# A hybrid attention layer on eight cores: the order of three joints, the engine of the high halves, and the last centring in two halves

**Trace summary.** How to read it: one execution, slowest core, us unless ns; L and a number is a source line. 1 busy time by engine, 2 the same in 40 slices (tenths; PEclk the granted TensorE clock), 3 DMA queues, 4 the chain that set the end, 5 groups by cost and what they waited for, 6 DMA issues and landing times.

```text
span 677.7 us, 9311 instructions; the slowest of 8 cores (675.3 to 677.7 us)
## 1 busy us (share of the span) xinstructions
PE 650.7 (96%) x3189; PEld 508.2 (75%) x3189; DVE 464.0 (68%) x852; ACT 362.3 (53%) x586; POOL 167.8 (25%) x396
## 2 busy tenths in 40 slices
PE   5999999989999999999999999989999999999995
PEld 4888788878989996666555666658778888888884
DVE  4967488886968668688869988466854545464446
ACT  4745476774477546888853434563344444444320
POOL 0058446570045233223321224421000000000001
PEclk9999999999999999999999999999999999999999
DMA  8943122263572139000000095004966445455101
GB/s 243 303 144 116 63 72 84 72 186 92 156 210 93 47 81 226 14 2 0 1 2 1 14 299 157 1 32 155 295 209 229 172 178 179 174 182 182 63 0 63
DMA packets 24607, 81.21 MB, mean 120 GB/s; under 512 B 3440, under 2 KB 11632, under 8 KB 19440
## 3 DMA queue, kind: packets, MB, share of 16 engines
q1 hardware_dynamic: 23440, 75.37, 34.8%
q0 software_dynamic: 1120, 5.24, 4.1%
HBM read 76.93 MB, written 1.05 MB: 115 GB/s over the span
## 4 chain that ended last, share of the span: by engine, by line
PE 49%; DVE 1%; issue 1%; POOL 1%; ACT 0%; POOLq 0%; DVEq 0%; ACTq 0%
PE bank L2059 16%; PE bank L2122 9%; PE bank L1598 7%; PE bank L2078 3%; PE bank L1574 3%; PE bank L1528 2%; PE bank L1558 2%; PE bank L1569 1%; PE bank L2051 1%; PE bank L2040 1%; PE bank L2054 1%; PE bank L1534 0%; PE bank L1596 0%; PE bank L1607 0%; POOL f_rinv L1339 0%
## 5 line engine op out<-in xcount | busy, mean ns | idle before, releaser
L2201 DVE TENSOR_TENSOR f_w_lo<-f_w_raw,f_w_hi 128x2048 fp32r<-128x2048 f32 x33 | 75.5, 2292 | 73.8 <-ACT f_w_hi L2152 73.8
L2152 ACT ACTIVATE f_w_hi<-f_w_raw 128x2048 fp32r<-128x2048 f32 x33 | 63.0, 1916 | 87.5 <-PE bank L2059 59.1
L1656 ACT ACTIVATE a_p<-bank 128x512 f32<-128x512 f32 (+3 forms) x140 | 64.3, 466 | 67.5 <-PE bank L1574 66.4
L509 PE MATMUL bank<-p_w_hi,p_x_hi 128*128 128x480 f32 (+1 forms) x256 | 97.4, 381 | 1.0 <-DVE p_x_lo L846 0.3
L509 PE MATMUL bank<-p_w_hi,p_x_lo 128*128 128x480 f32 (+1 forms) x256 | 95.4, 373 | 0.0
L509 PE MATMUL bank<-p_w_lo,p_x_hi 128*128 128x480 f32 (+1 forms) x256 | 95.3, 372 | 0.0
L1598 PE MATMUL bank<-a_p,v_all 128*65 128x512 f32 (+3 forms) x234 | 83.7, 441 | 0.0
L2059 PE MATMUL bank<-f_w_lo,f_h_hi 128*128 128x512 f32 x160 | 62.5, 391 | 0.0
L2059 PE MATMUL bank<-f_w_hi,f_h_hi 128*128 128x512 f32 x152 | 60.8, 400 | 0.0
L2059 PE MATMUL bank<-f_w_hi,f_h_lo 128*128 128x512 f32 x152 | 60.3, 397 | 0.0
L1558 PE MATMUL bank<-q_hh,k_t 128*128 128x512 f32 (+3 forms) x136 | 59.4, 437 | 0.7 <-ACT a_p L1656 0.6
(11 more groups left out here) (320 smaller groups left out, 1495.9 us busy)
## 6 DMA issues: line engine op xcount, KB each, us to landing
f_w_raw<-in_w_all SPq DMA_DIRECT2D x37, 1024.0 KB, 6.1
p_x_raw<-in_x_tiles SPq DMA_DIRECT2D x32, 512.0 KB, 4.2
q_w_raw<-in_w_q SPq DMA_DIRECT2D x6, 656.0 KB, 11.7
p_w_raw<-in_w_k SPq DMA_DIRECT2D x8, 240.0 KB, 16.8
p_w_raw<-in_w_v SPq DMA_DIRECT2D x8, 224.0 KB, 5.5
a_k<-k_t POOLq DMA_DIRECT2D x3, 512.0 KB, 11.5
a_k<-in_consts POOLq DMA_DIRECT2D x3, 512.0 KB, 13.6
q_x_raw<-in_xq_t SPq DMA_DIRECT2D x8, 128.0 KB, 7.9
```

The costliest lines, as they stand in the source:

```text
L509: mm = pe.matmul(z_ps[n % 2][:, 0:cols], x_slot(xs, n)[:, k], ws[:, k, 0:cols], start=(k == 0 and i == 0), stop=(k == KT - 1 and i == 2))
L1656: act.activation(p_t[:, s % P_RING, 0:w], ps_st[s % ST_BANKS][:, 0:w], ACT.Exp, scale=SCALE).then_inc(exp_done, 1)
L2152: act.activation(piece_hi(i), piece_raw(i), ACT.Copy).then_inc(w_hi_done, 1)
L2201: dve.tensor_tensor(piece_lo(i), piece_raw(i), piece_hi(i).bitcast(F32), ALU.subtract).then_inc(w_lo_done, 1)
```

**Timings so far.**

- median of the runs: 679.83 us
- the profiled execution's own time: 679.54 us
- its span, slowest core: 677.7 us (cores 675.3 to 677.7)
- granted TensorE clock, all cores: 0.996 to 0.998
- TensorE matmul busy: 650.7 us, 96%
- VectorE busy: 464.0 us, 68%
- ScalarE busy: 362.3 us, 53%
- GpSimd busy: 167.8 us, 25%

**Reference program.**

```python
def hybrid_layer(x, ...):
    (dq, dk, dv, iq, iw, ik, nq, kcm, vcm, ksl, vsl, kwn, vwn, ng) = split_columns(x @ w_in + b_in)
    ...                                    # rotary on queries and keys
    o_dsa = dsa_mixer(dq, dk, dv, iq, iw, ik)      # indexer, top 256 keys, softmax, P @ V
    o_nsa = nsa_mixer(nq, kc, vc, ksl, vsl, kwn, vwn, gates)   # compressed, selected, window
    mixed = jnp.concatenate([group_rms(o_dsa), group_rms(o_nsa)], axis=-1) * mix_gain
    h = layer_norm(ALPHA * x + mixed @ w_out, ln1_g, ln1_b)
    ffn = (jax.nn.silu(h @ w_gate) * (h @ w_up)) @ w_down
    return layer_norm(ALPHA * h + ffn, ln2_g, ln2_b)
```

**Modification.** The change has four parts. In the projections, `split_low` of tile 2 goes ahead of `low_x(5)`, and `split_low` of tile 14 ahead of one `add_index` and one `low_wv`. In the attention, the high halves of quad D10 are made by ScalarE, right behind the exponential of the same step, each engine with a semaphore of its own; D11 splits seven steps in place of five. The RMS factors, the scaling, the transposes of row tile 0 and what follows them go one to three steps later. In the last layer norm, the centring of a tile's 1024 columns is made in two operations of 512.

```diff
             if n > 4:
                 take(n - 1)
+            if n == 4:
+                split_low(n - 2)
             low_x(n + 1)
-            split_low(n - 2)
+            if n > 4:
+                split_low(n - 2)
...
         low_wv(1)
+        split_low(TILES - 2)
         add_index(mine[1])
         low_wv(2)
-        split_low(TILES - 2)
         low_wv(3)
...
-SPLIT_LAST = 5
+SPLIT_LAST = 7
...
-    w_at = {close + 4 + 2 * i: i for i in range(EARLY_PIECES)}
+    w_at = {close + 5 + 2 * i: i for i in range(EARLY_PIECES)}
...                                                        (GpSimd)
-            if s in plan.split:
+            if s in plan.split and steps[s][0] == len(quads) - 1:
                 high_p(s)
...
-            if s == close + 3:
+            if s == close + 4:
                 pool.memset(mix["power"][:, :], -0.5).then_inc(fixed_set, 1)
...                                                        (TensorE)
-                pe.wait_ge(p_hi_done, i + 1)
+                pe.wait_ge(p_hi_act if n < len(quads) - 1 else p_hi_pool, plan.split_no[s] + 1)
...
-            if s == close + 6:
+            if s == close + 9:
                 pe.wait_ge(scaled, len(EARLY_GROUPS))
...                                                        (ScalarE)
+        def high_p(s):
+            _, _, _, q0, q1 = steps[s]
+            w = 4 * (q1 - q0)
+            act.wait_ge(exp_done, s + 1)
+            act.activation(p_hi[:, s % P_RING, 0:w], p_t[:, s % P_RING, 0:w], ACT.Copy).then_inc(p_hi_act, 1)
...
             if s < S:
                 exponential(s)
+            if s in plan.split and steps[s][0] < len(quads) - 1:
+                high_p(s)
...
-            if s == close + 7:
+            if s == close + 10:
                 for half in range(2):
                     act.wait_ge(rows_turned, half + 1)
...                                                        (VectorE)
-            if s == close + 4:
+            if s == close + 6:
                 dve.wait_ge(gain_ld, 32)
...
-            if s == close + 7:
+            if s == close + 10:
                 for half in range(2):
                     dve.wait_ge(rows_hi, half + 1)
...
+        def centre_halves(n, dst, g):
+            own.settle()
+            dve.bn_aggr(aggr[:, n], stats[:, n].rearrange("p a s -> p (a s)")).then_inc(aggr_done, 1)
+            dve.wait_ge(aggr_done, n + 1)
+            for half in range(2):
+                cols = slice(half * HALF, (half + 1) * HALF)
+                dve.scalar_tensor_tensor(dst[:, cols], dst[:, cols], aggr[:, n, 0:1], mix[g][:, cols], ALU.subtract, ALU.mult).then_inc(centred, 1)
...
-            dve.wait_ge(centred, n + 1)
+            dve.wait_ge(centred, QT + 2 * T + half + 1)
             dve.wait_ge(rstd_done, n + 1)
...
-            centre(QT + T, x_in[:, T], "ln2_g")
+            centre_halves(QT + T, x_in[:, T], "ln2_g")
```

More of the change, by code:

```diff
@@ L1156, in __init__ @@
         self.split = {s: i for i, s in enumerate(s for s, (n, _, _, q0, q1) in enumerate(self.steps) if self.quads[n][:2] == ("D", QT - 1) and q1 - q0 >= SPLIT_FROM and (n < len(self.quads) - 1 or s < self.first[n] + SPLIT_LAST))}
+        self.split_no = {s: i - sum(t < self.first[n] for t in self.split) for s, i in self.split.items() for n in [self.steps[s][0]]}
         self.plain_last = max(self.last[n] for n, quad in enumerate(self.quads) if quad[0] != "D")
@@ L1299, in place @@
                 if s in self.split:
-                    run("pool", ("high", s), 0.1 + 4 * (q1 - q0) * 0.0015, ("exp", s))
+                    if n < Q - 1:
+                        run("act", ("high", s), 0.17 + 1.44 * w)
+                    else:
+                        run("pool", ("high", s), 0.1 + 4 * (q1 - q0) * 0.0015, ("exp", s))
             fill(s, self.between[s])
@@ L1436, in attention_phase @@
     bounds_set, below_done = sem("a_bounds_set"), sem("a_below_done")
-    v_hi_done, v_lo_done, p_hi_done, p_lo_done = sem("a_v_hi_done"), sem("a_v_lo_done"), sem("a_p_hi_done"), sem("a_p_lo_done")
+    v_lo_done, p_hi_act, p_hi_pool, p_lo_done = (sem(f"a_{k}") for k in ("v_lo_done", "p_hi_act", "p_hi_pool", "p_lo_done"))
     mask_d_done = [sem(f"a_mask_d_done{T}") for T in range(QT)]
@@ L1473, in high_p @@
             pool.wait_ge(exp_done, s + 1)
-            pool.tensor_copy(p_hi[:, s % P_RING, 0:w], p_t[:, s % P_RING, 0:w]).then_inc(p_hi_done, 1)
+            pool.tensor_copy(p_hi[:, s % P_RING, 0:w], p_t[:, s % P_RING, 0:w]).then_inc(p_hi_pool, 1)
         def split_values():
             pool.wait_ge(pv_done, plan.plain_last + 1)
-            pool.tensor_copy(v_hi, v_all[:, :, DK, :]).then_inc(v_hi_done, 1)
-            pool.wait_ge(v_hi_done, 1)
+            own.add(pool.tensor_copy(v_hi, v_all[:, :, DK, :]))
+            own.settle()
             pool.tensor_tensor(v_lo, v_all[:, :, DK, :], v_hi.bitcast(F32), ALU.subtract).then_inc(v_lo_done, 1)
         for s in range(L):
-            if s in plan.split:
+            if s in plan.split and steps[s][0] == len(quads) - 1:
                 high_p(s)
@@ L1848, in low_p @@
         def low_p(s):
-            _, _, _, q0, q1 = steps[s]
+            n, _, _, q0, q1 = steps[s]
             w = 4 * (q1 - q0)
-            dve.wait_ge(p_hi_done, plan.split[s] + 1)
+            dve.wait_ge(p_hi_act if n < len(quads) - 1 else p_hi_pool, plan.split_no[s] + 1)
             dve.tensor_tensor(p_lo[s % P_RING // 2][:, s % 2, 0:w], p_t[:, s % P_RING, 0:w], p_hi[:, s % P_RING, 0:w].bitcast(F32), ALU.subtract).then_inc(p_lo_done, 1)
```

**Effect.** Faster: a run takes 0.5% less time than it did.

| | before | after |
|---|---|---|
| median of the runs, us | 679.58 | 676.74 |
| ratio, with its 95% interval | | 0.995 [0.9937, 0.9964] |
| span of the slowest core, us | 677.7 | 673.6 |
| spans of all cores, us | 675.3 to 677.7 | 671.7 to 673.6 |
| TensorE matmul busy, us | 650.7 | 650.1 |

Two of the six times after, 724.96 and 728.13 us, fell under a lower granted clock on one die, and one of the six before took 758.98 us; they count in the medians but not in the ratio, which makes 679.58 x 0.995 = 676.2 us (interval 675.3 to 677.1 us). The prediction said 676.1 us.

The account below looks back on a forecast made before the run. The prediction took TensorE, busy for 96% of the span, as the bound. Its gains, 2.0 + 1.1 + 0.3 + 0.3 = 3.7 us, brought 679.8 to about 676.1 us, with a range of 674.2 to 678.8 us.

Parts of the forecast that it names:

- the high halves on ScalarE: Quad D10: moving fourteen high halves from GpSimd to ScalarE removes TensorE's 0.3 us wait for a low half of the probabilities.
- the key joints: Two key transposes where TensorE waits 3.0 us for VectorE's low halves: 2.0 us counted, as work moved back may become the next wait.
- the RMS transposes: Transposes of the early RMS rows: moving them three steps on removes TensorE's whole 1.1 us wait.
- the two further split steps: Last quad: two more steps exchange kinds of TensorE pass, adding 0.3 us at most.
- the last centring: Last layer norm: on no path, as VectorE finishes and sits 0.52 us until GpSimd's reciprocal root arrives; nothing counted.
- The feared case: Attention: ScalarE's copies release score banks about 0.4 us late in fourteen steps, 5.6 us, ending at 681.7 us; no separate chance.

**Why the time came out where the prediction put it, and which of its steps did not hold.**

The change makes the kernel 0.5% faster (ratio 0.995, from 679.58 to about 676.2 us). The main cause is the order of VectorE's work at two places of the key stage: the low halves of the keys now go ahead of other work there, and TensorE's key transposes, which had waited 3.0 us for them, wait no longer. With that reorder alone the key stage went from 120.0 to 118.2 or 118.3 us on every core, and the kernel from 679.18 to 677.26 us. The 1.8 us are half of the 3.65 us that the stages of the changed kernel are shorter by. The moves of the RMS rows, made alone, gave 1.0 us, the centring in halves alone 0.45 us, and the high halves on ScalarE alone 0.35 us. These add up to 3.6 us, so the parts hardly touch one another. The three smaller gains are read from stage lengths of one execution each, on which the eight cores agree within 0.1 us; in the kernel's time they hardly show, as the kernel before alone varies from 678.75 to 679.65 us.

The total, 676.1 us, and the range of 674.2 to 678.8 us held, but the total held by luck. Its terms add up to 3.7 us, and the stages gave 3.65: the key joints were counted 0.2 us too high, the RMS transposes 0.1 and the two further split steps 0.3 us, while the last centring, counted at nothing, gave 0.45 us.

- *The key joints, 2.0 of 3.0 us counted.* Measured 1.8 us. The prediction kept 1.0 us back, because work that is moved back might become the next wait, and it did: TensorE waits 1.09 us for a low half of the value weights now. The way there was longer than the prediction had it. One of VectorE's index additions comes 0.84 us later behind the key operations, ScalarE waits 2.10 us for it in place of 1.30 and makes the high half of the weights after that, and VectorE's low half starts 0.8 us later. The other 0.3 us had been hidden behind the key transposes.
- *The RMS transposes, the whole 1.1 us counted.* The moves alone gave 1.0 us, and the wait was gone. In the whole change 0.4 us of the wait is left, and it goes when the last quad splits five steps and not seven. So the two further split steps bring it: with their high halves in GpSimd's queue, the third RMS factor is made beside a VectorE operation of 2.29 us and takes 2.55 us in place of 0.55.
- *The two further split steps, at most 0.3 us counted.* A split step, which multiplies high and low halves of the probabilities, lasts 1.39 us where a plain one lasts 1.55 us, which is the 0.3 us for two. Against the wait that they bring they are worth nothing: D10 and D11 take 40.4 us with seven split steps and with five. The prediction left out what they do to GpSimd.
- *The high halves on ScalarE, one wait of 0.3 us counted.* Measured 0.35 us with this part alone, but not at the wait that was named. That one is still there, since it lies in the last quad, where GpSimd still makes the high halves. Another one of the same size, at the fourth split step of D10, went in its place, so the size was right by luck. The feared case, in which the copies hold up the exponentials and the kernel ends at 681.7 us, did not come: ScalarE kept 5.8 us of idle time ahead of the exponentials.
- *The last centring, nothing counted.* This is the step that failed. The prediction said that the centring lies on no path, because VectorE ends it and then waits for GpSimd. It does lie on the path, by way of GpSimd: the power operation beside it takes 1.40 us with a centring of 1024 columns, 0.87 us with halves and 0.55 us with VectorE idle. With halves it ends sooner, and so does the kernel, by 0.45 us.

The Trainium skill's page "SBUF — State Buffer", section "Who interferes with whom", says that a VectorE instruction with two inputs in SBUF contends with a GpSimd instruction that reads SBUF. The same page of the Trainium skill, section "Summary: rules for kernel authors", says that of two such instructions the one that issues second is blocked until the first is done. The trace agrees for the power operation, which in the kernel before ends 0.40 us after VectorE's operation (673.73 against 672.02 + 1.31 = 673.33 us). It does not show it for the addition just ahead, which starts 0.05 us after VectorE's operation and takes 0.19 us, as with VectorE idle. An addition that started 0.12 us after a VectorE operation of 0.69 us, in the changed kernel, took 0.62 us.

**What to carry to other kernels.**

Before calling an operation free because its engine waits behind it, look at the duration of what it waits for, and compare it with the same operation elsewhere in the trace: 0.55 us in one place and 1.40 us in another, on the same shape, is a sign that one engine holds the other up. A long VectorE operation next to a tiny GpSimd one on the critical path is worth cutting in two. To hold it back until GpSimd is done does not pay where it is needed itself: here that cost 0.45 us. In a queue that runs in order, put what is ready ahead of what still waits for another engine: VectorE stood 5.61 us for ScalarE with the key operations that TensorE needed right behind, and these had been ready for the last 1.07 us. Then follow what was moved back through the other engines: here 0.8 us of the gain came back as a wait by way of ScalarE.

**What the runs showed of the hardware that had not been expected.**

GpSimd's power operation on 128 single values took 0.55 to 0.58 us with VectorE idle, 0.87 us beside two VectorE operations of about 0.7 us, 0.96 and 1.04 us beside one of 0.75 us, 1.40 us beside one of 1.31 us and 2.55 us beside one of 2.29 us. With one operation beside it, it ended 0.40 to 0.41 us after VectorE's, at each of these three lengths. VectorE's own operation gained little from having the field to itself: 1.28 us in place of 1.31.
